# VectorE instead of ScalarE copies V out of PSUM in the attention stage of a hybrid decoder block

**Profile.** The page is one execution under the profiler, slowest core; times in us unless marked ns, Lnnn a source line. Parts: engine busy times, 40 slices in busy tenths (PEclk is TensorE's granted clock), DMA queues, the critical chain, the costliest instruction groups (busy, mean ns, idle before and its releaser), DMA issues.

```text
span 2213.8 us, 37292 instructions; the slowest of 8 cores (2198.3 to 2213.8 us)
## 1 busy us (share of the span) xinstructions
PE 2013.8 (91%) x11817; PEld 1069.1 (48%) x12040; DVE 968.2 (44%) x1666; ACT 906.7 (41%) x1751; POOL 348.1 (16%) x644
## 2 busy tenths in 40 slices
PE   4788877799999998577999998999999999999998
PEld 2555566444445666454444444444444444444443
DVE  5986566445555447454445422232222323232312
ACT  4656647524544555474225213232423232332311
POOL 1666544200002234341000020000000000000000
PEclk9999989799999999887999999999999999999999
DMA  6635557572234333627322595212020202020201
GB/s 177 140 87 141 140 156 189 113 179 79 79 115 112 103 74 111 159 74 145 113 95 79 109 203 117 74 39 76 21 95 20 95 20 95 20 95 10 86 1 58
DMA packets 81133, 215.52 MB, mean 97 GB/s; under 512 B 15408, under 2 KB 37168, under 8 KB 76720
## 3 DMA queue, kind: packets, MB, share of 16 engines
q1 hardware_dynamic: 73600, 166.45, 23.3%
q0 software_dynamic: 7344, 46.66, 12.6%
HBM read 205.48 MB, written 57.39 MB: 119 GB/s over the span
## 4 chain that ended last, share of the span: by engine, by line
PE 74%; DMA 6%; issue 6%; ACT 6%; DVE 4%; POOL 2%; SPq 2%; DVEq 0%; another core or an unknown queue 0%; ACTq 0%; POOLq 0%
PE bank L1642 14%; PE bank L1621 14%; PE bank L1626 14%; PE bank L1325 5%; PE bank L1330 5%; PE bank L799 4%; PE bank L1374 3%; PE bank L1346 2%; PE bank L1351 2%; DMA st<-att 2%; PE bank L805 2%; PE bank L610 2%; PE bank L1341 1%; PE bank L848 1%; DMA xst<-x 1%
## 5 line engine op out<-in xcount | busy, mean ns | idle before, releaser
L1621 PE MATMUL bank<-h2fm,wgu 128*128 128x512 bf16 x1382 | 329.9, 379 | 2.5 <-DVE xres L1430 1.2
L1626 PE MATMUL bank<-h2fm,wgu 128*128 128x512 bf16 x1378 | 329.9, 379 | 1.6
L1599 DVE TENSOR_TENSOR actb<-silu,bank 128x512 bf16<-128x512 f32 x176 | 121.1, 688 | 426.4 <-PE bank L1626 412.9
L1642 PE MATMUL bank<-wd,actb 128*128 128x512 bf16 x1376 | 305.2, 380 | 1.7
L1561 ACT ACTIVATE silu<-bank 128x512 f32<-128x512 f32 x176 | 105.1, 597 | 406.9 <-PE bank L1621 405.5
L1621 PEld LDWEIGHTS bank<-h2fm,wgu 128*128 128x128 bf16 x1408 | 137.7, 98 | 167.5 <-issue 1.6
L1626 PEld LDWEIGHTS bank<-h2fm,wgu 128*128 128x128 bf16 x1408 | 137.8, 98 | 166.1
L1642 PEld LDWEIGHTS bank<-wd,actb 128*128 128x128 bf16 x1408 | 136.9, 98 | 160.2 <-issue 1.4
L949 ACT ACTIVATE prob<-bank,ob 128x256 bf16<-128x256 f32 (+1 forms) x384 | 140.0, 428 | 135.5 <-DVE ob L1043 88.7
L799 PE MATMUL bank<-wg,h_fm 128*128 128x512 bf16 x711 | 180.2, 397 | 7.6 <-DMA wg<-wqkv 2.0
L1037 DVE TENSOR_REDUCE mx<-bank 128x2 f32<-128x256 f32 (+1 forms) x192 | 109.2, 569 | 89.8 <-PE bank L837 59.6
(11 more groups left out here) (192 smaller groups left out, 2895.5 us busy)
## 6 DMA issues: line engine op xcount, KB each, us to landing
xst<-x SPq DMA_DIRECT2D x32, 512.0 KB, 7.0
xres<-x SPq DMA_DIRECT2D x32, 512.0 KB, 5.0
x1buf<-xres SPq DMA_DIRECT2D x32, 512.0 KB, 3.3
xf<-x1buf SPq DMA_DIRECT2D x32, 512.0 KB, 4.4
xr<-x1buf SPq DMA_DIRECT2D x32, 512.0 KB, 3.4
out<-xr SPq DMA_DIRECT2D x32, 512.0 KB, 2.6
maty<-ssm_mats SPq DMA_DIRECT2D x16, 896.0 KB, 7.0
dpw<-wdp POOLq DMA_DIRECT2D x8, 1664.0 KB, 16.8
```

Of the source, the lines that this page charges most:

```text
L1599: e.tensor_tensor(out=AC3[:, c, :], in0=silu[m % 2][:], in1=banks[2 + m % 2][:, :], op=ALU.mult).then_inc(sg["f_act"], 1)
L1621: ins = e.matmul(banks[m % 2][:, :], lhsT=W[:, kc, cs], rhs=H2[:, kc, :], start=kc == 0, stop=kc == 7)
L1626: ins = e.matmul(banks[2 + m % 2][:, :], lhsT=W[:, 8 + kc, cs], rhs=H2[:, kc, :], start=kc == 0, stop=kc == 7)
L1642: ins = e.matmul(bF[k % 3][:, :], lhsT=AC3[:, c, i * 128:(i + 1) * 128], rhs=WDF[c][:, half * 512:(half + 1) * 512], start=c == 0, stop=c ...
```

**Timings so far.**

| what | value |
|---|---|
| time, median of 3 runs | 2223.49 us (2218.11 to 2455.42) |
| time of the profiled execution | 2215.33 us |
| its span on the slowest core (all cores: 2198.3 to 2213.8 us) | 2213.8 us |
| TensorE busy | 2013.8 us (91%) |
| VectorE busy | 968.2 us (44%) |
| ScalarE busy | 906.7 us (41%) |
| 100 to 200 us (attention, first sequence) | PE 81.85, DVE 76.84, ACT 61.92 us busy, granted clock 0.93 |
| 300 to 400 us (attention, first sequence) | PE 76.30, DVE 65.39, ACT 64.25 us busy, granted clock 0.88 |
| 800 to 900 us (attention, second sequence) | PE 92.18, DVE 67.78, ACT 54.97 us busy, granted clock 0.98 |
| 900 to 1000 us (attention, second sequence) | PE 66.56, DVE 44.95, ACT 54.65 us busy, granted clock 0.83 |

**Computes.**

```python
h = rmsnorm(x, norm_mix_g[layer])
proj = h @ w_in[layer]
qkv = proj[..., :QKV_W].reshape(B, S, 3, N_ATTN_HEADS, HEAD_DIM)
q = partial_rope(qkv[:, :, 0], pos)
k = partial_rope(qkv[:, :, 1], pos)
v = qkv[:, :, 2]
for gi, (window, dilation) in enumerate(ATTN_GROUPS):   # blocks of 128 queries
    s = jnp.einsum('bdnqhe,bdnkhe->bdnhqk', qb, kk) * (HEAD_DIM ** -0.5)   # keys of this block and the one before
    p = jnp.exp(jnp.where(valid, s, NEG_INF) - m)
    o_g = jnp.einsum('bdnhqk,bdnkhe->bdnhqe', p, vv) / l
# the three groups are merged by a softmax over their log-sum-exps
```

**Change tried.** The copy of V from PSUM into the tile vaug leaves ScalarE's function evac, and a new VectorE function v_copy makes the same copy with the same waits. VectorE runs v_copy of block ix+3 in step ix, behind the copy of the transposed probabilities (ptcopy) and the even part of the state space work, and ahead of the odd part and of the setup and norm pieces of that step. Blocks 0 to 2 are copied ahead of the loop, with the first sequence's norm pieces put between them. The wait on b_qk ahead of the merge stage is added, since b_evac no longer comes after it on the same engine.

```diff
@@ act_b, evac
                 e.activation(out=qktm[k][:], in_=bQK[:, :], func=AF.Copy).then_inc(sg["b_qk"], 1)
-                e.wait_ge(sg["b_proj"], n + 1)
-                if ix < 6:
-                    e.wait_ge(sg["b_vinit"], 6 * q + ix + 1)
-                else:
-                    e.wait_ge(sg["b_pv"], n - 4)
-                e.activation(out=heads(vaug[ix % 6][:])[:, :, 0:64], in_=heads(bV), func=AF.Copy).then_inc(sg["b_evac"], 1)
@@ dve_b
+            def v_copy(ix):
+                n = N0 + ix
+                e.wait_ge(sg["b_proj"], n + 1)
+                if ix < 6:
+                    e.wait_ge(sg["b_vinit"], 6 * q + ix + 1)
+                else:
+                    e.wait_ge(sg["b_pv"], n - 4)
+                e.tensor_copy(out=heads(vaug[ix % 6][:])[:, :, 0:64], in_=heads(bV)).then_inc(sg["b_evac"], 1)
+
@@ dve_b, ahead of the loop
+            v_copy(0)
             qkcopy(0)
+            for k_ in (1, 2):
+                v_copy(k_)
+                if q == 0:
+                    dve_a(e, k_ + 1)
+                    dve_a_evac(e, k_ + 1)
             if q == 0:
-                for t in range(2, 4):
-                    dve_a(e, t)
-                    dve_a_evac(e, t)
                 dve_a(e, 4)
@@ dve_b, in the loop
                 if ix >= 1:
                     ptcopy(ix - 1)
                 dve_c(e, q, 2 * ix)
+                if ix + 3 < NBLK:
+                    v_copy(ix + 3)
@@ pe_d
                     if tb == 0 and dc == 0:
+                        e.wait_ge(sg["b_qk"], (q + 1) * NBLK)
                         e.wait_ge(sg["b_evac"], (q + 1) * NBLK)
```

**Forecast.** No engine limits the attention stages throughout; TensorE leads but idles in short waits circling through VectorE and ScalarE. From about 2222 us, 16 to 20 us won less 6 to 10 given back, net about 10, gave 2212 us, range 2188 to 2234.

**Outcome.** Run time went up by 1.2%.

The change makes the kernel slower: the ratio of its time to that of the kernel before is 1.0124, with a 95% interval of 1.0076 to 1.0172. The profiled execution took 2246.87 us, with a span of 2245.3 us on the slowest core (all cores: 2225.8 to 2245.3 us). The median of its four executions is 2404.86 us because two of them met a disturbance that the kernel before meets too; the ratio is that of the other two, 2246.87 and 2247.6 us, to like executions of the kernel before.

The account below looks back on a forecast made before the run.

Parts of the forecast that it names:

- 16 to 20 us as won: Attention stages: of the 24.6 us TensorE's q and k transposes stand for ScalarE's late copy of V, 16 to 20 won.
- 6 to 10 us as given back: First sequence: norm pieces move behind the projection, maxima and q, k copies come later, V projection waits longer; 6 to 10 us.
- a wait of the V projection of 10.3 us: First sequence: the V projection already waits 10.3 us for VectorE's copies of q and k, and would wait longer.
- the strongest way to the other side: Loaded first stage: delays of about 1 us in each of some 30 steps exceed the whole gain, giving about 2235 us.
- the slack that it gave VectorE: First stage: VectorE usually stands at the copy of the probabilities until TensorE has transposed them, 42.2 us in 25 waits.
- most of its half: Second sequence: few norm and setup pieces there, so most of its half of the 24.6 us should be won.
- The 40 us of work that VectorE gains: VectorE gains 96 copies, judged by a 420 ns reduction: about 40 us added, some 20 us in each stage.
- the work taken from ScalarE frees little by itself: ScalarE loses 37 us of work, freeing little, since it waits 43.1 us for VectorE's maxima in the first stage.

**Why the prediction was wrong.**

The prediction took 16 to 20 us as won, because TensorE's transposes of q and k would no longer stand for a late copy of V, and 6 to 10 us as given back, because VectorE would be later with its other work. It forecast 2212 us, within 2188 to 2234. The kernel took about 2247 us, a ratio of 1.0124 (1.0076 to 1.0172), and both terms were mis-sized.

The main cause of the loss is the place of VectorE's copy of V, ahead of the norm pieces of the first sequence: from block 0 to 16 the kernel lost 27 us (148.9 us after 122.0), and with the norm pieces put ahead of the copies, all 96 still on VectorE, it took 0.9990 of the time before. While VectorE stood for the V projection, the norm pieces behind it (the copy of the transposed norm and the next norm) stood too. On core 4 TensorE then waited 18.1 us, after 2.9, for the normed rows, did the V projection later, and the next copy waited again. The Trainium skill, "DVE: scalar operands, raw-bit mode, write accounting and state across instructions", section 5, says of the order on VectorE: "The DVE's queue is one in-order queue". The trace agrees: the norm of block 2, at 35.76 us before, started at 42.58 us, behind a copy of V that had stood 3.78 us and started at 42.24.

It shows in the times of blocks, in us from VectorE's copy of the transposed q and k of one block to that of another, medians over the eight cores of one execution of each kernel:

| kernel | ratio to before | first sequence, 0 to 1 | 1 to 16 | 16 to 47 | second sequence, 0 to 47 |
|---|---|---|---|---|---|
| before | 1 | 11.5 | 110.2 | 247.8 | 321.6 |
| the change | 1.0124 | 19.2 | 130.8 | 245.7 | 323.9 |
| the change, norm pieces ahead of the copies before the loop | 1.0125 | 13.2 | 126.3 | 245.0 | 322.3 |
| the change, norm pieces ahead of the copies in the loop | 1.0023 | 19.3 | 110.2 | 246.9 | 320.5 |
| both of these | 0.9990 | 12.6 | 109.1 | 245.2 | 320.6 |
| before, VectorE only waits at the copies' places | 1.0172 | 16.6 | 133.5 | 256.4 | 326.8 |
| VectorE copies V of late blocks only | 0.9992 | 12.1 | 109.2 | 246.8 | 320.0 |

The loss of the change lies in two columns, 7.7 us ahead of block 1 and 20.6 us in blocks 1 to 16. Each goes, but for 1.7 us ahead of block 1, when the order is turned round at that place, and both go when it is turned at both, with all 96 copies still on VectorE. The wait without any copy brings the loss back by itself. Three remarks. Block 0 of the first sequence comes 2.6 us later with the change, and still 2.8 us later with both orders turned. In the second sequence, where four norm pieces stand behind copies of V, the change took 49.0 us for the first eight blocks, 45.5 before, and 45.3 with both orders turned. And the ratio of the third row is carried by one of its three executions (2264.89 us; the others took 2238.22 and 2240.81); its columns are those of the 2240.81 us one.

Point by point:

1. What is given back was put at 6 to 10 us, beside a wait of the V projection of 10.3 us that was already there. From block 0 to 16 alone this term measured 27 us. The prediction saw the mechanism (norm pieces move behind the projection) and named about 1 us in each of some 30 steps as the strongest way to the other side, with 2235 us, just outside its own range. The step that failed is the slack that it gave VectorE: it read 42.2 us of waits at the copy of the probabilities, from 100 to 430 us, as time that VectorE could spend. Most of them lie behind block 16: on the core on which they were read, core 0, they came to 3.3 us up to block 16 and 33.5 us from there to block 47. Up to block 16 VectorE was busy 105.0 of 119.4 us on core 4, which left 14.4 us for waits. With the change its idle time rose by 22.3 us there, and the stretch by 27.9: 16.6 us of new idle time of TensorE and 11.3 us of longer busy time, at a granted clock of 0.90 after 0.96. The prediction also overlooked the few copies ahead of the loop, which alone cost 7.7 us: before, VectorE made the norm of block 2 right behind the copy of q and k of block 0; after, it stood 3.8 us, then 5.6 us, for projections first.

2. What is won was put at 16 to 20 us out of the 24.6 us that the transposes stood for V. With VectorE copying V only in the late blocks, where all but 0.2 us of it lay, the wait fell to 1.1 us, and the ratio was 0.9992 (0.9982 to 1.0002), 0 to 4 us. In the second sequence, where most of its half was expected, the attention took 320.0 us after 321.6. The step that failed is the one from a wait in the list to time on the path: from block 16 to 47 of the first sequence on core 0, 12.6 us left the list of TensorE's waits and 11.0 us came back in other lines (45.4 against 43.8 us in all). Part of that is the term of point 1 again: from block 16 to 28, where setup pieces stand behind the copy, the transposes' 5.2 us went and the V projection's wait for VectorE's copy of q and k grew from 0.2 to 8.0 us; with VectorE only waiting at these places it was 4.4 us. Whether the other waits that grew had stood right behind the one that went, or were made by the move as well, is not shown: no run takes the transposes' wait away without giving VectorE the copy. The Trainium skill, "Perfetto Trace Analysis", section "Optimization Strategy", advises to find the gaps on the engine in question and to make what they wait for start sooner or finish faster. Here that was done, and a wait of 12.6 us gone made the sum of the waits 1.6 us shorter: what ends the gap next, and what wait the move itself makes, have to be looked up as well.

3. The 40 us of work that VectorE gains were right in size: 96 copies of 427 ns, 40.9 us. It is not what cost the time: with all of them on VectorE, norm pieces first, the kernel took 0.9990 (0.9977 to 1.0003) of the time before. That the work taken from ScalarE frees little by itself held too: it went here as well, and the kernel gained 0.1%, which the interval does not tell from nothing.

4. Open is one thing. The kernel before with VectorE only waiting, and copying nothing, took 1.0172 of the time before, more than the change: from block 16 to 47 and in the second sequence it took 10.7 and 2.9 us longer than the change did. A lower granted clock is not needed for the first: in that stretch it was 0.82 on four cores and 0.90 to 0.91 on the other four (0.90 to 0.92 before), and the stretch took 256.4 us on core 0, at 0.90, as on core 4, at 0.82. In this kernel ScalarE still copies V, so the transposes go on standing for it (5.3 us from block 16 to 28 on core 0) beside the V projection's wait for VectorE (4.4 us there). How much of the difference this makes was not separated.

**What to carry to other kernels.**

A job moved to another engine brings its wait along, and everything behind it in that engine's queue inherits the wait; put it behind the work that is ready, and behind whatever its own producer needs next. Judge an engine's slack stretch by stretch, where the job will stand, not over a stage. A wait in the list is not yet a gain: before you count it, look which other wait would have ended at nearly the same time, and which wait the move itself makes.

**What the runs showed of the hardware.**

From block 0 to 16 on core 4 the mean granted clock was 0.96 before, 0.90 with the change, 0.85 with VectorE only waiting where the change puts its copies, and 0.99 with the copies on VectorE behind the norm pieces (1 stands for 2.4 GHz; in these four stretches a mean below that is a mixture of 2.4 and 1.2 GHz). Over all cores it was 0.93 to 0.97, 0.87 to 0.91, 0.85 to 0.86 and 0.98 to 0.99. TensorE stood idle 19.8, 36.3, 33.6 and 19.9 us of these stretches on core 4 (length less busy time). Its busy time for nearly the same work was 99.65 us before, and 110.99 and 116.59 us in the two kernels with the lower clocks, so there a wait that idled TensorE went with a loss beyond its own length. The Trainium skill, "TensorE: Matmul & The Clock Gate", Part 1, says that the default state is throttled and that activity releases the throttle. The trace agrees in so far as the two kernels with the longer idle time had the lower clocks; within each pair the clock does not follow from the idle time.

A copy of 128 x 256 f32 elements from PSUM to bf16 took 427 ns on VectorE and 387 ns on ScalarE.
